# Other tokens for each core in a hybrid attention and expert layer: one parity of a 128-token block, keys and values of 384 tokens, squares from the transposed x

### What is the reference?

```python
h  = x + W_out[ GLA_group(n1(x)) ++ DilatedAttn_group(n1(x)) ]
x' = h + PEER(n2(h))
out = RMSNorm_final(x')
```

```python
DILATED_PATTERNS = ((128, 1), (512, 4), (2048, 16))
valid = (jnp.abs(off) <= radius) & (k_pos[:, None, :] >= 0) & (k_pos[:, None, :] < L)
```

### What was edited?

A core owns the 64 tokens of one parity of a block of 128: cores 0 and 1 share the first block, and so on. Odd cores run through time backwards. The core's list of tokens has two halves of 256: first all tokens of its own parity, own ones ahead, then the others, paired with them. With this order no own token attends to one of the last 128 of the list, so keys and values of the attention are computed for 384 tokens (SEEN). The gated heads still use all 512, and their own block has 128 tokens, of which half are own: the sums of gates are written in order of time and read by halves, a carry is added to the far part, and the block's weights are made relative to its middle. The "xs" loads are gone: ScalarE squares each tile of the transposed x, VectorE adds the squares up, and one matmul against ones sums over the partitions. Square root and reciprocal are taken of all 516 values. The gate's weights are a tensor of its own for each core. Some hand-written places in the order of work move. On the cores the output rows are put back in order by the host.

```diff
+AT = 3
+SEEN = AT * P
...
-ORDER = (["av0"] * 4 + ["gate", "gk"] + ["gq"] * 4 + ["gk", "gr0", "gr0"] * 2 + ["gk"] + ["gr1"] * 4 + ["av1", "aq0", "aq0"]
+ORDER = (["av0"] * 4 + ["gate", "gk"] + ["gq"] * 4 + ["gk", "gr0", "gr0"] * 2 + ["gk"] + ["gr1"] * 4 + ["aq0", "aq0", "av1"]
...
-OWN_BANKS = (3, 4, 5, 4, 5)
+OWN_BANKS = (4, 5, 4, 5, 4)
+HEAD_BANKS = (3, 0, 1, 2)
...
-LOADS = ([("x", 0), ("w", 0)] + [(what, i) for i in range(1, XT) for what in ("w", "x")] + [("xs", j) for j in range(XT)]
+LOADS = ([("x", 0), ("w", 0)] + [(what, i) for i in range(1, XT) for what in ("w", "x")]
...
                     eng.wait_ge(s_act_lo, QUARTER * (m + 1))
-                elif what == "xs":
...
-                pool.wait_ge(s_at_copied, h + 1)
-                for d in range(2):
-                    nc.gpsimd.affine_select(out=at[:, h % 2, d], in_=at[:, h % 2, d], compare_op=ALU.is_ge, fill=0.0, base=0,
-                                            pattern=[[1 - 2 * d, OWN]], channel_multiplier=2 * d - 1).then_inc(s_at_masked, 1)
+                pool.wait_ge(s_at_copied, 2 * (h + 1))
+                for b in range(2):
+                    for d in range(2):
+                        nc.gpsimd.affine_select(out=at[:, b, d], in_=at[:, b, d], compare_op=ALU.is_ge, fill=0.0, base=-1 if b > d else 0,
+                                                pattern=[[1 - 2 * d, OWN]], channel_multiplier=2 * d - 1).then_inc(s_at_masked, 1)
...
+                if h:
+                    eng.wait_ge(s_decayed, 7 * h)
+                    eng.wait_ge(s_scores, h)
+                for d in range(2):
+                    block = in_time(decay[:, n, T * d:T * d + P])
+                    link.mark(nc.scalar.activation(grow[:, d], block, ACT.Exp, bias=mid[:, n, 0, d:d + 1], scale=-1.0 / TAU))
+                    last = link.mark(nc.scalar.activation(q_local[:, d], in_time(decay[:, n, T * d:T * d + P])[:, 0], ACT.Exp, bias=mid[:, n, 1, d:d + 1], scale=1.0 / TAU))
+                link.after(last)
                 nc.scalar.activation(decay[:, n], decay[:, n], ACT.Exp, scale=1.0 / TAU).then_inc(s_decay, 1)
 
             def copy_at(h):
                 eng.wait_ge(s_scores, h + 1)
-                if h >= 2:
-                    eng.wait_ge(s_mix, h - 1)
-                nc.scalar.activation(at[:, h % 2], psum[0:OWN, h, 0:P].rearrange("p (d q) -> p d q", q=OWN),
-                                     ACT.Copy, scale=r_tok[0:OWN, 0:1]).then_inc(s_at_copied, 1)
+                if h:
+                    eng.wait_ge(s_mix, h)
+                for b in range(2):
...
+            def squares(i):
+                if i:
+                    eng.wait_ge(s_x_added, i)
+                nc.scalar.activation(sq, buffer(turn_of_features(i)), ACT.Square).then_inc(s_x_square, 1)
 
...
+                squares(i)
             split(M_GATE)
-            root(r_tok[:, :], s_inverse, 1, s_rms)
+            root(r_all[:, :], s_inverse, 1, s_rms)
+            split(M_GK[0])
             value_rows(0)
-            split(M_GK[0])
             gate_logs(0)
             split(M_GK[1])
             gate_exps(0)
...
+                tokens = T if m in M_GK else SEEN
+                o = o[:, 0:tokens]
                 for k in range(KD):
                     between(m, k)
-                    nc.tensor.matmul(o, hi[:, k], act_hi[:, k], start=(k == 0), stop=False)
-                    nc.tensor.matmul(o, lo[:, k], act_hi[:, k], start=False, stop=False)
-                    last = nc.tensor.matmul(o, hi[:, k], act_lo[:, k], start=False, stop=(k == KD - 1))
+                    nc.tensor.matmul(o, hi[:, k], act_hi[:, k, 0:tokens], start=(k == 0), stop=False)
+                    nc.tensor.matmul(o, lo[:, k], act_hi[:, k, 0:tokens], start=False, stop=False)
...
-                    for s in range(TT):
+                    for s in range(AT):
                         x_hi, x_lo = act_hi[:, k, P * s:P * (s + 1)], act_lo[:, k, P * s:P * (s + 1)]
                         nc.tensor.matmul(psum[:, s], x_hi, hi[:, i], start=(k == 0), stop=False)
                         nc.tensor.matmul(psum[:, s], x_hi, lo[:, i], start=False, stop=False)
...
-                if m == M_GK[0]:
-                    pe.wait_ge(s_v_rows, 4)
+                if m == M_GK[1]:
+                    pe.wait_ge(s_v_rows, AT)
                 elif m == M_GQ[0]:
                     pe.wait_ge(s_own_x, 1)
+                    pe.wait_ge(s_gate_taken, 1)
                 elif m == M_GR0[0]:
-                    pe.wait_ge(s_gate_taken, 1)
+                    pe.wait_ge(s_inverse, 1)
                 elif m == M_GR1[0]:
-                    pe.wait_ge(s_r_bc, 1)
-                elif m == M_GK[3]:
...
+                elif m == M_AK[1]:
+                    pe.wait_ge(s_v_rows, 2 * AT)
+                elif m == M_AK[2]:
+                    pe.wait_ge(s_gla_y, 2)
+                elif m == M_AK[3]:
+                    pe.wait_ge(s_ak_taken, 2)
...
+                if m == LAST and k == LAST:
+                    sum_squares()
+                elif m == M_GK[0] and k == 6:
                     z(0)
                 elif m == M_GK[1] and k == 3:
                     turn(0)
-                elif m == M_GK[1] and k == 9:
-                    scores(0)
                 elif m == M_GK[1] and k == 13:
                     z(2)
-                elif m == M_GK[2] and k == 8:
+                elif m == M_GK[1] and k == 14:
+                    scores(0)
+                elif m == M_GK[2] and k == 5:
+                    scores(1)
+                elif m == M_GK[2] and k == 10:
                     z(3)
-                elif m == M_GK[3] and k == 3:
+                elif m == M_GK[3] and k == 4:
+                    scores(2)
+                elif m == M_GK[3] and k == 9:
                     turn(1)
                 elif m == M_AV[1][0] and k == 1:
                     turn(2)
@@ -848,18 +886,9 @@
 
...
+                if m == M_GQ[1]:
                     z(1)
-                elif m == M_GR0[1]:
-                    scores(1)
...
+            def sum_squares():
+                pe.wait_ge(s_x_added, XT)
+                nc.tensor.matmul(psum[:, 5], ones[:, :], sq_sum, start=True, stop=True)
+                for s in range(TT):
+                    last = nc.tensor.matmul(psum[:, 6, s:s + 1], sq_sum[:, P * s:P * (s + 1)], ones[:, 0:1], start=True, stop=True)
+                last.then_inc(s_r_sums, 1)
...
+                cum, back = decay[:, n, 0:T], decay[:, n, T:SPAN]
+                link.mark(nc.vector.tensor_tensor_scan(cum, scan_m, la[:, 0:T], 0.0, ALU.mult, ALU.add))
+                link(nc.vector.tensor_tensor_scan(back, ones[:, :], la[:, T:SPAN], 0.0, ALU.mult, ALU.add))
+                far, others, steps = in_time(cum)[:, :, NEAR_2:HALF], in_time(cum)[:, :, OWN:HALF], in_time(la[:, 0:T])[:, :, OWN:HALF]
+                link.mark(nc.vector.tensor_copy(total, back[:, P - 1:P]))
+                for c, near in enumerate((NEAR_1, NEAR_2)):
+                    link(nc.vector.scalar_tensor_tensor(out=far, in0=carry_m[c].unsqueeze(1).broadcast_to([P, 2, P]), scalar=cum[:, 2 * near - 1:2 * near],
+                                                        in1=far, op0=ALU.mult, op1=ALU.add))
+                link.mark(nc.vector.tensor_tensor(la[:, T:SPAN], back, la[:, T:SPAN], ALU.subtract))
+                link(nc.vector.tensor_tensor(others, others, steps, ALU.subtract))
+                link.mark(nc.vector.tensor_scalar(back, la[:, T:SPAN], -1.0, total, ALU.mult, ALU.add))
+                link(nc.vector.tensor_tensor(steps, steps, earlier_m.unsqueeze(1).broadcast_to([P, 2, HALF - OWN]), ALU.mult))
+                link.mark(nc.vector.tensor_tensor(others[:, 0], others[:, 0], steps[:, 1], ALU.add))
+                link(nc.vector.tensor_tensor(others[:, 1], others[:, 1], steps[:, 0], ALU.subtract))
+                middles = decay[:, n, MID_F:MID_B + 1:MID_B - MID_F]
+                link.mark(nc.vector.tensor_scalar(mid[:, n, 0], middles, 1.0 / TAU, None, ALU.mult))
...
+                nc.vector.tensor_tensor(stored(ke), stored(gk), in_time(decay[:, n, 0:T]), ALU.mult).then_inc(s_decayed, 1)
                 for d in range(2):
-                    nc.vector.tensor_tensor(kd[:, d], gk[:, 0:OWN], grow[:, n, d], ALU.mult).then_inc(s_decayed, 1)
-                    nc.vector.scalar_tensor_tensor(out=qd[:, n, d], in0=gq_t[:, h], scalar=float(DK) ** -0.5, in1=decay[:, n, T * d:T * d + OWN],
-                                                   op0=ALU.mult, op1=ALU.mult).then_inc(s_decayed, 1)
+                    nc.vector.tensor_tensor(kd[:, d], stored(gk)[:, :, 0:OWN], grow[:, d], ALU.mult).then_inc(s_decayed, 1)
+                    for out, by in ((qd[:, d], in_time(decay[:, n, T * d:T * d + P])[:, 0]), (qi[:, d], q_local[:, d])):
+                        nc.vector.scalar_tensor_tensor(out=out, in0=gq_t[:, h], scalar=float(DK) ** -0.5, in1=by,
```

(45 more changed lines are left out.)

286 lines of the change are left out of this document (147 added, 139 removed).

### Where does the old version spend its time?

The page is one execution under the profiler, slowest core; times in us unless marked ns, Lnnn a source line. Parts: engine busy times, 40 slices in busy tenths (PEclk is TensorE's granted clock), DMA queues, the critical chain, the costliest instruction groups (busy, mean ns, idle before and its releaser), DMA issues.

```text
span 820.1 us, 7020 instructions; the slowest of 8 cores (812.4 to 820.1 us)
## 1 busy us (share of the span) xinstructions
PE 622.6 (76%) x2808; PEld 336.8 (41%) x2808; DVE 338.3 (41%) x526; ACT 141.2 (17%) x200; POOL 205.7 (25%) x163
## 2 busy tenths in 40 slices
PE   8899999999999999999984045565555465466665
PEld 7688666687777767854531011111111111011111
DVE  3532745243212444145459996335334343333200
ACT  3484662322032212011211010000000000000100
POOL 0110011000000001001055748443544544544200
PEclk9899999999999999999997565556656655755799
DMA  8998743788646323999879999999999999999996
GB/s 184 341 318 293 246 165 154 276 296 278 246 157 235 147 103 150 320 342 346 328 244 337 346 343 336 329 343 342 344 318 345 344 342 330 339 342 345 337 334 239
DMA packets 33890, 235.94 MB, mean 288 GB/s; under 512 B 3809, under 2 KB 3937, under 8 KB 5697
## 3 DMA queue, kind: packets, MB, share of 16 engines
q0 software_dynamic: 19168, 137.27, 49.0%
q1 hardware_dynamic: 14546, 98.06, 34.2%
q10 hardware_dynamic: 144, 0.17, 0.1%
HBM read 234.96 MB, written 0.52 MB: 287 GB/s over the span
## 4 chain that ended last, share of the span: by engine, by line
PE 48%; DMA 39%; DVE 5%; issue 3%; POOL 2%; ACT 1%; SPq 1%; another core or an unknown queue 0%; DVEq 0%; POOLq 0%; ACTq 0%
DMA late<-peer_v,vbuf 32%; PE psum L734 6%; DMA ring_more<-peer_v,vbuf 6%; PE psum L672 4%; PE psum L674 3%; PE psum L673 3%; PE psum L706 3%; PE psum L756 3%; PE psum L707 3%; PE psum L708 3%; PE psum L1090 3%; PE psum L689 2%; PE psum L745 2%; PE psum L690 2%; PE psum L691 2%
## 5 line engine op out<-in xcount | busy, mean ns | idle before, releaser
L1090 PE MATMUL psum<-late 128*64 128x512 f32 x232 | 92.9, 946 | 62.7 <-DMA late<-peer_v,vbuf 62.6
L1484 DVE SCALAR_TENSOR_TENSOR ring<-ring,late 128x2048 f32<-128x2048 f32 x37 | 84.3, 2290 | 103.6 <-DMA ring<-peer_u,vbuf 103.6
L1090 PE MATMUL psum<-ring_more,late 128*64 128x512 f32 x128 | 50.4, 931 | 71.3 <-DVE late L1492 44.0
L1109 DVE TENSOR_TENSOR w_parts<-ring,w_parts 128x2048 fp32r<-128x2048 f32 x23 | 53.2, 2313 | 81.2 <-ACT w_parts L456 81.1
L1090 PE MATMUL psum<-ring,late 128*64 128x512 f32 x152 | 52.0, 820 | 40.2 <-DMA ring<-peer_v,vbuf 40.2
L1090 PEld LDWEIGHTS psum<-late 128*64 128x64 f32 x232 | 20.3, 195 | 136.7 <-DMA late<-peer_v,vbuf 104.6
L444 POOL DMA_INDIRECT late<-peer_v,vbuf x29 | 50.9, 1755 | 66.9 <-PE psum L1090 62.6
L706 PE MATMUL psum<-w_parts,act 128*128 128x512 f32 x128 | 52.7, 412 | 5.0 <-DVE act L1189 2.8
L1090 PEld LDWEIGHTS psum<-ring_more,late 128*64 128x64 f32 x128 | 11.0, 193 | 110.3 <-DVE late L1492 50.0
L456 ACT CAST w_parts<-ring 128x2048 fp32r<-128x2048 f32 x24 | 45.6, 1902 | 57.3 <-PE psum L708 19.9
L1484 DVE SCALAR_TENSOR_TENSOR ring_more<-ring_more,late 128x2048 f32<-128x2048 f32 x16 | 36.6, 2290 | 43.2 <-DMA ring_more<-peer_u,vbuf 43.2
(11 more groups left out here) (233 smaller groups left out, 938.5 us busy)
## 6 DMA issues: line engine op xcount, KB each, us to landing
ring<-weights SPq DMA_DIRECT2D x65, 1024.0 KB, 9.1
late<-weights SPq DMA_DIRECT2D x10, 1024.0 KB, 14.5
ring<-x_tok SPq DMA_DIRECT2D x8, 1024.0 KB, 15.9
ring_more<-weights SPq DMA_DIRECT2D x5, 1024.0 KB, 18.8
ring<-x_t SPq DMA_DIRECT2D x3, 1024.0 KB, 21.0
ring<-x_t SPq DMA_DIRECT2D x4, 256.0 KB, 9.3
ring<-weights SPq DMA_DIRECT2D x4, 256.0 KB, 9.3
late<-sub_keys POOLq DMA_DIRECT2D x1, 1024.0 KB, 12.1
```

The lines of the kernel that those rows point to most:

```text
L1090: last = nc.tensor.matmul(psum[OWN * e:OWN * (e + 1), H_BANKS[i]], spread[:, b % 2, k], v_rows[:, BLOCK * c:BLOCK * (c + 1)], start=False, ...
L1109: nc.vector.tensor_tensor(w_lo[:, w % 2], buffer(turn_of(m)), w_hi[:, w % 2].bitcast(F32), ALU.subtract).then_inc(s_w_lo, 1)
L1484: nc.vector.scalar_tensor_tensor(out=row, in0=row, scalar=1.0, in1=n2, op0=ALU.mult, op1=ALU.mult, accum_out=dots[:, r:r + 1]).then_inc(s_ ...
```

### How long did it take before?

| | us |
|---|---|
| median of 3 runs | 825.84 |
| lowest, highest | 825.2, 885.74 |
| profiled execution | 821.81 |
| its span on the slowest core (1) | 820.1 |
| spans of the eight cores | 812.4 to 820.1 |
| TensorE busy | 622.6 |
| VectorE busy | 338.3 |
| GpSimd busy | 205.7 |
| ScalarE busy | 141.2 |

### Did it help?

Change in run time: -3.7%.

The changed kernel takes 795.21 us against 825.84 us of the kernel before, a ratio of 0.9627, interval 0.9612 to 0.9643, so 30.6 us less. Each is the median of five runs, two of them in a slower state that some executions of either kernel fall into; the ratio compares the fast ones. The forecast was a saving of 35 us and, between the two times that stood for the kernel before, 788 us. The profiled execution of the changed kernel is 794.4 us, its span 792.5 us on the slowest core (2), 784.4 to 792.5 on the eight.

The account below looks back on a forecast made before the run. TensorE bounds the first stage, DMA gathers the second. Savings of 42.3 us less 2.5 and 2.3 give 37.5; DMA caps this near 35, so 788 us, forecast range 785 to 797, 8 in 10 within 777 to 803.

Parts of the forecast that it names:

- Two stages in a row, the change in the first: TensorE-bound stage, then one bound by gathers of expert rows; time saved in the first moves the second forward unless held.
- Columns and matmuls, 42.3 us: Key, value and attention-pair matmuls on TensorE: 384 columns at 173 ns for 227, fewer value matmuls; saves 42.3 us.
- Squares: Squaring x on ScalarE, adding on VectorE: hidden beside TensorE, nothing gained or lost; summing matmuls some 1.3 us.
- Gated heads, 2.5 us: Gated-head stage: more VectorE and ScalarE work, a 1.7 us wait before the second value job; costs 2.5 us, ends 2 and 12.
- Rival 4: Gated stage, gate tile to second value job: new waits lower TensorE's clock, up to +85 us, 870 us; chance 0.03.
- Attention, 2.3 us: Shorter attention key tiles reach fixed places sooner: 3.3 us of waits, less about 1 us of bank waits; ends 0 and 5.
- Pair c: Third operation of the attention pairs, inside key tiles: 1 us of waiting for each of two pairs.
- The way to the end: From the 24 weight loads of 1 MB through the gathers: DMA allows 34.5 to 36 us, TensorE 37.5; likeliest 35.
- The sign that came up: Gather stage at the end of the kernel: longer than 400 us would show the forecast wrong.
- Larger saving: TensorE saves more than summed and the weight burst begins sooner: 40 to 46 us, 776 to 785 us; chance 0.18.
- Margins missed: Gated heads cost 3 us each, first value tiles lose 4 to VectorE: saving 21 us, 800 to 805; chance 0.18.
- No change: Within 2%: freed DMA time does not come forward, as the weight burst starts no earlier; 809 to 838 us; chance 0.07.

Follow-up runs that it names:

- the two pairs of traces: Changed kernel and kernel before, each profiled twice: first 795.21 against 825.84 us, then again on one chip without edit, 790.0 against 822.1 us.

### Why the prediction held, point by point, and the step that missed

- **Two stages in a row, the change in the first.** Held, in both directions: what is put back ahead of the late loads returns in full (8.6 us for 8.1, 10.6 for 10.9), behind them in part (3.5 of 7.7); what is taken away behind them gives nothing (of 5.1). The four terms put back one at a time cost 6.1 + 8.6 + 7.3 + 10.6 = 32.6 us, beside 32.1 for the whole change; so the smaller gains and the new costs about cancel.
- **Columns and matmuls, 42.3 us.** Held: 173 ns a matmul, 8.2 us for three later value tiles, 10.6 for all four. Putting the first value tiles' fourth block back costs 7.3 us, where the forecast had 8.3 (7 net of the squares' matmuls); net, the start of the gate tile moved by 5.8 us (63.1 to 57.3) and 8.6 (65.3 to 56.7) between the slowest cores of the two pairs of traces. The forecast gave no reason for reading the term on the slowest core; in that it was lucky.
- **Squares.** The work on ScalarE and VectorE cost nothing, as put. The matmuls that sum are 1.7 us net (1.89 - 0.23) where the forecast had 1.3. What the missing "xs" loads give by themselves was not run.
- **Gated heads, 2.5 us.** The wait at the second value job is 1.60 us against 1.7. Mis-sized is the term of the score matmuls, forecast to grow by 0.1 a head. TensorE, first and last records of one head's scores, before and then after:

```profile
144.53 0.22 PE L954 MATMUL psum<-work 128*64 128x64 f32 x1
...
144.85 0.94 PE L956 MATMUL psum<-work 128*128 128x128 f32 x6
```

```profile
97.08 0.32 PE L989 MATMUL psum<-work 128*64 128x128 f32 x1
...
98.26 0.49 PE L992 MATMUL psum<-work 128*128 128x128 f32 x2
```

From first start to last end 1.26 and 1.67 us: 0.4 a head, 1.6 in all, and the same by the time until the tile's next matmul starts (4.3 and 5.9 us for the four heads). The stage still lost less than forecast, 2.7 - 1.5 = 1.2 us, and the two timelines of TensorE say why: against the 1.6 of the scores and the 1.6 of the wait stand 0.8 us of spreading matmuls behind the gate, 0.7 us since z(h) is four matmuls for six (4.3 for 5.0 us for the four heads), and 0.5 us of a wait before a transposition that is gone. The forecast had set the spreading matmuls against another wait and 0.4 us for turn(1st), which both did not come, and had no term for z(h).
- **The clock in that stage.** Rival 4 gave the new waits a price in clock and the forecast none. It does exist: behind the 1.6 us five to eight matmuls run at 1.2 GHz on some cores, at a cost of 1.6 us more; it ends there and never holds the stage. In the nine traces that have this wait it befell 25 of 72 cores, from none to five of the eight. In the forecast I had argued from 2.0 us of idle pieces at a clock of 1.00; those are three of 0.5 to 0.8 us, this is one of 1.6. The Trainium skill ("TensorE: Matmul & The Clock Gate", section "What's actually happening") has the throttled state as the default; by that the fall behind a pause agrees, and the cores that kept their clock behind the same pause show that a pause of this size does not decide it alone.
- **Attention, 2.3 us.** The waits sum to 2.1 (0.7, 0.4, twice 0.5) against 3.3 before the banks' 1.0 was taken off. Pair c is the mis-sized one, 1.0 in all for 2. The 1.0 taken off held: key tiles waited 0.9 us for a bank before (L672 behind L1309) and do not after.
- **The way to the end: the step that missed.** "The only slack to be closed is the 6.5 us near 410 us", so a cap of 34.5 to 36 us. The mechanism held, the size did not: 35 us were forecast, 30.6 and 32.1 measured. On one chip the first late load moved by 30.6 us on the slowest core (326.0 to 295.4), the stretch behind it shrank by 2.7, of 6.5 (by 4.4 on the median core): together 33.3 us on the slowest cores' spans (820.3 to 787.0). In the first pair of traces it moved by 29.3 and the stretch grew by 1.7; the queues moved 1% less there over 400 us, which is some 4 us. Queue time that is idle in one stretch does not all come back: from the dip of before to none is 25 x (329 - 258) / 339 = 5.2 us of transfers, of which the end saw 2.7 to 4.4. Where the rest goes is open.
- **The sign that came up.** A gather stage longer than 400 us was to show the forecast wrong. From the first gather to the end it is 420.1 us, but it was 408.6 before, so the sign was set without a measure. It is no slower gather: on one chip 137.8 MB were moved behind the first gather (413.7 us at 333 GB/s) where it had been 135.0 (406.6 us at 332), since of the same 163 MB behind the first late load some 3 fewer have been moved when the gathers begin.
- **The rivals.** Larger saving: TensorE did save 39.1 us for 37.5, but the end did not come sooner for it, by the cap. Margins missed: no gated key tile waited, and VectorE's 7.7 us a tile kept up in the first value tiles. No change and slower: excluded.

### What carries over to other kernels?

Where a TensorE stage feeds a stage bound by transfers, find the first transfer that starts the full stretch: here a microsecond saved ahead of it was worth a microsecond, and behind it only as much as the queues were idle, and not all of that. When tiles become shorter, places counted in matmuls inside them must move with them; here the saved columns came back as 2.1 us of four small waits, and one call placed a tile too late cost 1.5 to 3.1 us. Where cores get their first data at different times, read a term on the slowest core, look whether the others change at all, and do not trust one pair of traces.

### What had not been expected of the hardware

In one trace the same pause of 1.60 us at the same matmul is followed by the full clock on four cores and by 1.2 GHz for five to seven matmuls on the other four (records of 0.39 and 0.63 us, granted clock 1.00 and 0.56 over 3 us). And matmuls at the low clock need not cost anything: in the first value tiles 8 of them more or fewer moved the start of the gate tile by 0.1 us (median core), as TensorE there waits for splits, and these for the data of x.
